# Four RMS norms of a two-layer trunk: statistics as a column per token, the first gate slot split by K, weight pieces split ahead of the residual

## The chip, the cores and the metric

The kernel runs on one core of one Trainium2 chip. The metric is the device time of one execution in microseconds (us); the list of runs before has three.

## The reference, cut to what matters

256 tokens (128 context, 128 latent) of width 1024 pass two layers. Each layer has two sub-layers, and each sub-layer begins with a norm whose result feeds every matmul after it:

```
h  = rmsnorm(x, g_norm1) * (1 + scale1) + shift1      # per token over 1024 channels
p  = h @ w_in ; four mixers A..D on slices of p ; merge with sigmoid gates
x  = x + gate1 * (merged @ w_o)
h2 = rmsnorm(x, g_norm2) * (1 + scale2) + shift2
x  = x + gate2 * swiglu(h2)        # layer 0: dense, width 3584
x  = x + gate2 * moe_swiglu(h2)    # layer 1: router, top 2 of 8 experts
rmsnorm(x, g) = x * rsqrt(mean(x*x) + 1e-6) * g
```

shift, scale and gate come from SiLU(cond) through a per-layer map `w_ada`.

## The kernel before, in words

**Layout.** Activations are kept transposed: `xT` holds the channels in 8 tiles of 128 partitions, with 256 token columns each (two groups of 128). PSUM `ps` has 8 banks of 512 columns.

**Weights.** SyncE loads slots of up to 2 MB into a ring of three (`raw`); slot s is issued when slot s-3 has been given back, for a weight slot when its last piece has been split (`lo_piece`), for a `w_ada` slot when TensorE has used it (`ada_used`). A half slot (index H) has two pieces, c_ = 0 and 1. ScalarE copies a piece into `whi` (`hi`, counted by `hi_piece`), VectorE subtracts it from the raw one into `wlo` (`lo`, counted by `lo_piece`), and TensorE does three matmuls per tile (`mm3`: hi by hi, hi by lo, lo by hi). There are four piece buffers, given back by `piece_used`.

**Order.** Each engine works through its own list, strictly in order: for every half H, ScalarE does `hi(H)` and then `task(H-1)`, VectorE `lo(H)` and then `task(H-1)`. Where H is the first half of a sub-layer (norm n = 1, 2, 3 of 0 to 3; n = 3 has no H), the order is written out by hand: ScalarE does `task(H-1)`, `hi(H,0)`, `norm_root`, `hi(H,1)`, `norm_hi`; VectorE `task(H-1)`, `norm_mean`, `lo(H,0)`, `norm_apply`, with `lo(H,1)` inside it.

**A norm.** The last task of the sub-layer before adds the residual to `xT` on VectorE (scalar_tensor_tensor on 128x128, four per pair of tiles). ScalarE squares the tiles (`square`), TensorE sums them over channels (`stat`: a matrix of ones as the stationary operand, the squares moving, 8 fp32 matmuls of 256 columns, so that each partition gets the sum of each token as a row), VectorE takes the mean (`norm_mean`), ScalarE the root (`norm_root`), VectorE the reciprocal, then for each pair of tiles `norm_unit` (x times the reciprocal root), `norm_modulate` (four instructions), and `norm_lo` after ScalarE's `norm_hi`. TensorE starts on a pair of tiles when `norm_lo` of it is done (`normed`).

**TensorE at a norm.** `stat(n)`, then the `ada` matmuls that stand before the half (two units before the feed-forward of layer 0, two before the mixer of layer 1), then filler matmuls (`keep_busy`), then the half. After piece c_ = 1 of the first half it turns the two ada rows (`turn_ada`), for which ScalarE must have copied them (`keep_ada`, which stands behind `norm_hi` in its list). In the feed-forward's first slot (`gate`) every piece holds 128 output columns and all 8 tiles of K. The mixer's first slot (`tok`) is already split by K, two tiles to a piece.

**The end of a sub-layer.** The mixer's output slot writes bank 0 to 3, two tiles to a bank; the last half of the feed-forward adds one piece to all eight tiles and then the other.

**Experts.** After norm 3 the router's matmuls wait for the router's weights, a small load that GpSimd issues at the end of the mixer; then the eight experts stream from memory for the rest of the time.

## Time and profile before

| | us |
|---|---|
| three runs: median (lowest to highest) | 1728.55 (1726.82 to 1729.73) |
| span of the profiled execution | 1723.9 |
| the execution's own time | not listed apart from the three runs; their median lies 4.65 above the span |
| TensorE busy | 1651.9 (96%) |
| VectorE, ScalarE, GpSimd busy | 705.5 (41%), 555.6 (32%), 90.4 (5%) |

The span runs from the first to the last instruction. A matmul's record overlaps the next one's, so busy time of TensorE is not a measure of its load. Norm 0 lies at 20 to 35 us, norm 1 at 284 to 303, norm 2 at 568 to 587, norm 3 at 816 to 830; the experts take the time from there on.

### The profile page before, as it was taken

Reading aid. Unit: us, or ns where it says so; the run is one execution under the profiler, and the core shown is the slowest. Engines: PE = TensorE matmul, PEld = TensorE weight load, DVE = VectorE, ACT = ScalarE, POOL = GpSimd, SP = SyncE. Lnnn points to the kernel's source line nnn. Section 1 sums busy time; section 2 is a strip of 40 time slices with the busy share of each in tenths; the row PEclk is TensorE's granted clock in tenths of the full one; section 3 lists DMA queues with packets and bytes.
Section 4 is the critical chain, followed back from the end, with each engine's and each line's share of the span. In section 5 each row is a group of like instructions: output and inputs, shape, how many; then the busy total and the mean of one; then the engine's idle time right before and its main releaser. Section 6 shows DMA issues by size and latency. Waiting matters only on the chain.

```text
span 1723.9 us, 29438 instructions
## 1 busy us (share of the span) xinstructions
PE 1651.9 (96%) x12995; PEld 1059.2 (61%) x12995; DVE 705.5 (41%) x1079; ACT 555.6 (32%) x849; POOL 90.4 (5%) x105
## 2 busy tenths in 40 slices
PE   6999999999999999999999979999999998899998
PEld 4799988998999799998756423333333332333323
DVE  3578676444444667766786120101101002011111
ACT  3544533443433445543754110111111111111111
POOL 3110032000000010013000000000000000000000
PEclk9999999999999999999999999999999999899999
DMA  9564587677766454444788999999998999999996
GB/s 354 168 225 154 195 293 239 234 277 256 261 251 222 165 178 160 159 176 156 285 325 336 387 407 415 414 411 414 406 406 353 367 398 415 408 413 414 408 416 271
DMA packets 159456, 525.44 MB, mean 305 GB/s; under 512 B 5204, under 2 KB 11570, under 8 KB 152160
## 3 DMA queue, kind: packets, MB, share of 16 engines
q1 hardware_dynamic: 157088, 519.68, 78.7%
q0 software_dynamic: 2240, 3.88, 0.9%
q8 instruction: 102, 1.67, 0.4%
q14 instruction: 26, 0.21, 0.0%
HBM read 521.80 MB, written 1.74 MB: 304 GB/s over the span
## 4 chain that ended last, share of the span: by engine, by line
PE 78%; DVE 8%; DMA 8%; ACT 2%; SPq 2%; issue 2%; POOL 1%; ACTq 0%; DVEq 0%; POOLq 0%
PE ps L1828 12%; PE ps L1830 11%; PE ps L1829 11%; PE ps L2410 11%; PE ps L2320 9%; PE ps L2315 6%; DMA raw<-in_w_e_gate_dram 3%; PE ps L2331 2%; PE ps L2307 2%; PE ps L1834 2%; DVE wlo L1161 2%; SPq L603 2%; DMA e_raw<-in_w_e_gate_dram 2%; PE ps L2247 2%; PE ps L1898 2%
## 5 line engine op out<-in xcount | busy, mean ns | idle before, releaser
L1828 PE MATMUL ps<-acts_hi,whi 128*128 128x256 f32 x1600 | 460.8, 288 | 12.2 <-DVE big L1513 4.4
L1829 PE MATMUL ps<-acts_lo,whi 128*128 128x256 f32 x1600 | 452.5, 283 | 0.0
L1830 PE MATMUL ps<-acts_hi,wlo 128*128 128x256 f32 x1600 | 452.4, 283 | 0.0
L1161 DVE TENSOR_TENSOR wlo<-raw,whi 128x1024 fp32r<-128x1024 f32 (+1 forms) x220 | 264.6, 1244 | 165.6 <-ACT whi L727 165.3
L1828 PEld LDWEIGHTS ps<-acts_hi,whi 128*128 128x128 f32 x1600 | 306.4, 192 | 32.8 <-issue 21.2
L1829 PEld LDWEIGHTS ps<-acts_lo,whi 128*128 128x128 f32 x1600 | 306.6, 192 | 0.8 <-issue 0.7
L1830 PEld LDWEIGHTS ps<-acts_hi,wlo 128*128 128x128 f32 x1600 | 306.5, 192 | 0.0
L727 ACT ACTIVATE whi<-raw 128x1024 fp32r<-128x1024 f32 (+1 forms) x220 | 220.0, 1050 | 61.3 <-PE ps L1830 24.8
L2315 PE MATMUL ps<-e_raw,KTt 128*32 128x512 f32 x384 | 167.5, 592 | 1.3 <-DMA e_raw<-in_w_e_gate_dram 0.8
L2320 PE MATMUL ps<-e_raw,KTt 128*32 128x512 f32 x1104 | 161.2, 593 | 0.0
L2410 PE MATMUL ps<-e_raw,QT 128*32 128x512 f32 x1040 | 145.5, 594 | 0.0
L2414 PE MATMUL ps<-e_raw,QT 128*32 128x512 f32 x240 | 109.0, 594 | 0.0
L1069 ACT ACTIVATE QT<-ps 128x384 f32<-128x384 f32 (+1 forms) x49 | 21.1, 431 | 245.3 <-PE ps L1834 245.1
L1756 DVE TENSOR_TENSOR big<-ps,big 96x512 f32<-96x512 f32 x12 | 13.1, 1095 | 205.6 <-PE ps L2320 205.6
L2320 PE MATMUL ps<-raw,KTt 128*32 128x512 f32 x624 | 91.5, 593 | 0.0
L2320 PEld LDWEIGHTS ps<-e_raw,KTt 128*32 128x32 f32 x1104 | 44.8, 110 | 64.6 <-issue 64.6
L2315 PE MATMUL ps<-raw,KTt 128*32 128x512 f32 x192 | 83.7, 592 | 0.5 <-DVE KTt L1756 0.5
L2410 PEld LDWEIGHTS ps<-e_raw,QT 128*32 128x32 f32 x1040 | 37.3, 110 | 76.2 <-issue 74.3
L1039 ACT ACTIVATE big<-ps 96x512 f32<-96x512 f32 (+1 forms) x35 | 20.8, 594 | 172.0 <-PE ps L2320 131.6
L1756 DVE TENSOR_TENSOR big<-big 32x512 f32<-32x512 f32 (+2 forms) x16 | 17.2, 1074 | 143.6 <-ACT big L997 143.4
L2315 PEld LDWEIGHTS ps<-e_raw,KTt 128*32 128x32 f32 x384 | 41.6, 110 | 49.4 <-issue 49.4
L997 ACT ACTIVATE big<-ps 32x512 f32<-32x512 f32 (+1 forms) x81 | 48.0, 592 | 69.4 <-PE ps L2301 39.5
(351 smaller groups left out, 2232.9 us busy)
## 6 DMA issues: line engine op xcount, KB each, us to landing
e_raw<-in_w_e_down_dram SPq DMA_DIRECT2D x38, 2048.0 KB, 18.9
e_raw<-in_w_e_gate_dram SPq DMA_DIRECT2D x36, 2048.0 KB, 16.8
e_raw<-in_w_e_up_dram SPq DMA_DIRECT2D x34, 2048.0 KB, 18.8
raw<-in_w_ada_dram SPq DMA_DIRECT2D x24, 2048.0 KB, 8.3
raw<-in_w_in_dram SPq DMA_DIRECT2D x22, 2048.0 KB, 8.1
raw<-in_w_e_up_dram SPq DMA_DIRECT2D x22, 2048.0 KB, 14.3
raw<-in_w_e_gate_dram SPq DMA_DIRECT2D x20, 2048.0 KB, 17.5
raw<-in_w_e_down_dram SPq DMA_DIRECT2D x18, 2048.0 KB, 16.3
```

The source lines that it names most:

```text
L603: sp.dma_start(e_load(kind, ch, i)[1], src)\
L727: act.activation(h, part, ACT.Copy).then_inc(hi_piece, 1)
L997: return act.activation(dst[to:to + n, :], src, ACT.Copy)
L1161: tt(w, part, h.bitcast(F32), ALU.subtract).then_inc(lo_piece, 1)
L1828: mm(out, a_hi, b_hi, start=start, stop=False, skip_group_check=shared)
L1829: mm(out, a_hi, b_lo, start=False, stop=False, skip_group_check=shared)
L1830: return mm(out, a_lo, b_hi, start=False, stop=stop, skip_group_check=shared)
L1834: return pe.transpose(out, x, ident[0:x.shape[0], 0:x.shape[0]])
L2315: ins = mm(strip(UP_PARTS[n], 3), tokens(k0 + k, n), cols(wu, k, 1), start=first and k == 0, stop=last and k == 3)
L2320: ins = mm(strip(bank, t), tokens(k0 + k, t), cols(w, k, half), start=first and k == 0, stop=last and k == 3)
L2410: ins = mm(strip(B_Y + n, t), hidden(k, t), half(k, n), start=first and k == 0, stop=last and k == (1 if n and S == 3 else 3))
L2414: ins = mm(strip(Y_PARTS[t], 3), hidden(2 + k, t), half(2 + k, 1), start=first and k == 0, stop=last and k == 1)
```

## The change

- The stationary operand of `stat` is now the squares and the moving one eight columns of ones, so a token's sum lies in its own partition: `rstd` is 2 columns and no longer 256. Mean, root and reciprocal work on 2 columns. `spread_root` brings the result back to a row for all partitions (the column, broadcast, as stationary operand, the identity moving) in PSUM, where `norm_unit` reads it.
- For norms 1 and 3 VectorE adds the first six squared tiles into two (`sum_squares`), so that TensorE has four tiles to sum and not eight. The last two tiles are squared one by one.
- The root's table is loaded ahead (`load_roots`).
- The first gate slot is split by K: each of its four pieces holds two tiles of K and all 512 output columns.
- Both pieces of the half behind a norm are split (`hi`, `lo`) ahead of the last residual; the pieces of the half after it are split inside the norm.
- The last output piece of the mixer goes to bank 4, so that tile 6 can be added while tile 7 is being made. The last half of the feed-forward finishes tile after tile.
- The filler matmuls at norms 1 and 2 are gone.

```diff
+SQUARES = (0, 4, 9, 14)
+RSTD_BANK = (3, 7, 7, 2)
...
-        rstd = big[:, 4096:4352]
+        rstd = small[:, 180:182]
...
-            elif kind in ("tok", "na_qk"):
+            elif kind in ("tok", "na_qk") or kind == "gate" and i == 0:
                 k, w, part = 2, width, whole[:, 2 * n:2 * n + 2, :]
```
ScalarE's order at a norm:
```diff
                 if n:
-                    task(H - 1)
+                    if n == 1:
+                        task(H - 1)
                     hi(H, 0)
+                    hi(H, 1)
+                    if n == 2:
+                        task(H - 1)
+                    for j in (6, 7):
+                        square_tile(n, j, *((wo_read, j - 2) if n == 1 else (ff_read, j - 2)))
+                    hi(H + 1, 0)
                     norm_root(n)
-                    hi(H, 1)
+                    hi(H + 1, 1)
```
VectorE, with its order at a norm at the end:
```diff
+            def sum_squares(n):
+                dve.wait_ge(sq_done, SQUARES[n] + 2)
+                link(tt(sq[:, 0:2, :], sq[:, 0:2, :], sq[:, 2:4, :], ALU.add))
+                dve.wait_ge(sq_done, SQUARES[n] + 3)
+                tt(sq[:, 0:2, :], sq[:, 0:2, :], sq[:, 4:6, :], ALU.add).then_inc(sq_sum, 1)
...
-                link(dve.reciprocal(rstd, rstd))
+                dve.reciprocal(rstd, rstd).then_inc(rstd_col, 1)
+                dve.wait_ge(rstd_up, n + 1)
...
-                            if k == 0:
-                                lo(H, 1)
+                            if k == 2:
+                                lo(H + 1, 0)
                         link(ins)
                         norm_modulate(n, k + 2)
+                        if n < 3 and k == 4:
+                            lo(H + 1, 1)
...
                 if n:
+                    norm_scale(n, 0, KT)
+                    if n == 1:
+                        sum_squares(n)
+                    lo(H, 0)
+                    lo(H, 1)
                     task(H - 1)
                     norm_mean(n)
-                    lo(H, 0)
                     norm_apply(n, H)
```
TensorE:
```diff
+            def spread_root(n):
+                pe.wait_ge(rstd_col, n + 1)
+                if n == 1:
+                    pe.wait_ge(mod_kept, 10)
+                for g in range(2):
+                    ins = mm(rstd_row(n)[:, tok(g)], rstd[:, g:g + 1].to_broadcast([P, P]), ident, start=True, stop=True)
+                ins.then_inc(rstd_up, 1)
```
The first gate slot on TensorE:
```diff
+                    if hh < 2:
+                        normed(1, 4 * hh + 2 * c_)
+                        for kk in range(2):
+                            k = 4 * hh + 2 * c_ + kk
+                            for j in range(4):
+                                ins = mm3(ps[:, j // 2, NT * (j % 2):NT * (j % 2) + NT], wh[:, kk, P * j:P * j + P],
+                                          wl[:, kk, P * j:P * j + P], hT_hi[:, k, :], hT_lo[:, k, :],
+                                          k == j % 2 == 0, k == KT - 1, shared=True)
...
-                                keep_busy(7, 4 if k == 2 else 3)
...
                         stat(n)
+                        spread_root(n)
                 if H:
                     for a in units_before(H):
                         ada(a)
-                if n:
-                    keep_busy(7, 6)
```

## Rows read from the trace of the kernel before

**Rows 1.** The page's head: span and instructions.
```profile
span 1723.9 us, 29438 instructions
```
**Rows 2.** TensorE's groups, 315 to 566 us: count, busy, mean ns, idle before.
```profile
L1828 PE MATMUL ps<-acts_hi,whi 128*128 128x256 f32 x630 | 180.1, 286 | 0.0
```
**Rows 3.** VectorE's timeline around norm 1: start, length, line, operation, operands.
```profile
284.11 1.13 DVE L1528 SCALAR_TENSOR_TENSOR xT<-ps,modT,xT 128x128 f32<-128x128 f32 x4 [4.63 <-PE ps L1830]
...
289.23 1.75 DVE L1216 RECIPROCAL big<-big 128x256 f32<-128x256 f32 x1
291.02 0.69 DVE L1195 TENSOR_TENSOR big<-xT,big 128x512 f32<-128x512 f32 x1
...
303.87 2.36 DVE L1161 TENSOR_TENSOR wlo<-raw,whi 128x1024 fp32r<-128x1024 f32 x2 [1.23 <-ACT whi L727]
...
319.05 0.69 DVE L1540 TENSOR_TENSOR big<-big,ps 128x512 f32<-128x512 f32 x1 [1.89 <-PE ps L1830]
```
**Rows 4.** ScalarE's timeline around norm 1.
```profile
288.16 0.42 ACT L746 ACTIVATE big<-big 128x256 f32<-128x256 f32 x1
...
301.82 1.07 ACT L766 ACTIVATE qk<-ps 128x512 f32<-128x512 f32 x2
...
313.22 0.60 ACT L906 ACTIVATE big<-ps 128x512 f32<-128x512 f32 x1 [4.14 <-PE ps L1830]
```
**Rows 5.** SyncE's queue around norm 1: time of issue.
```profile
276.01 0.37 SPq L557 DMA_DIRECT2D raw<-in_w_ff_gate_dram  x1
289.44 0.37 SPq L557 DMA_DIRECT2D raw<-in_w_ff_up_dram  x1
```
**Rows 6.** DMA issues, 270 to 300 us: size, us from issue to landing.
```profile
raw<-in_w_ff_gate_dram SPq DMA_DIRECT2D x1, 2048.0 KB, 7.7
raw<-in_w_ff_up_dram SPq DMA_DIRECT2D x1, 2048.0 KB, 13.2
```
**Rows 7.** SyncE's queue before norm 2.
```profile
559.11 0.37 SPq L557 DMA_DIRECT2D raw<-in_w_in_dram  x1
```
**Rows 8.** DMA issues, 550 to 600 us.
```profile
raw<-in_w_in_dram SPq DMA_DIRECT2D x1, 1664.0 KB, 7.9
```
**Rows 9.** VectorE's timeline around norm 2.
```profile
566.06 4.23 DVE L1557 SCALAR_TENSOR_TENSOR xT<-ps,modT,xT 128x128 f32<-128x128 f32 x16 [6.98 <-PE ps L1830]
...
575.44 0.69 DVE L1195 TENSOR_TENSOR big<-xT,big 128x512 f32<-128x512 f32 x1
...
587.94 1.96 DVE L1161 TENSOR_TENSOR wlo<-raw,whi 128x832 fp32r<-128x832 f32 x2 [1.07 <-ACT whi L727]
```
**Rows 10.** ScalarE's timeline around norm 2.
```profile
586.05 1.07 ACT L766 ACTIVATE qk<-ps 128x512 f32<-128x512 f32 x2
```
**Rows 11.** TensorE's timeline around norm 2.
```profile
586.69 1.14 PE L1834 MATMUL ps<-consts,qk 128*128 128x128 f32 x8 [0.26 <-ACT qk L766]
...
589.02 0.46 PE L1828 MATMUL ps<-whi,acts_hi 128*128 128x416 f32 x1 [0.33 <-DVE wlo L1161]
```
**Rows 12.** TensorE's timeline behind norm 3.
```profile
821.27 3.92 PE L2209 MATMUL ps<-consts,modT 128*128 128x128 f32 x32
825.86 1.03 PE L2215 MATMUL ps<-big,qk 128*8 128x256 f32 x4 [0.66 <-DMA qk<-in_shape_consts_dram]
...
834.54 0.37 PE L2234 MATMUL ps<-qk,ones 128*128 128x8 f32 x2
```
**Rows 13.** ScalarE's timeline behind norm 3.
```profile
835.05 0.20 ACT L985 ACTIVATE qk<-qk 128x2 f32<-128x2 f32 x1 [1.16 <-DVE qk L1616]
```
**Rows 14.** ScalarE's timeline around norm 0.
```profile
34.63 1.69 ACT L727 ACTIVATE whi<-raw 128x832 fp32r<-128x832 f32 x2 [1.64 <-DMA raw<-in_w_in_dram]
```
**Rows 15.** TensorE's timeline in the experts: matmuls after idle time.
```profile
868.06 0.50 PE L1828 MATMUL ps<-whi,xe_hi 128*128 128x512 f32 x1 [3.19 <-DVE KTt L1780]
...
1007.52 4.00 PE L2345 MATMUL ps<-raw,KTt 128*32 128x512 f32 x30
...
1037.09 8.87 PE L2345 MATMUL ps<-e_raw,KTt 128*32 128x512 f32 x32 [5.34 <-DMA e_raw<-in_w_e_gate_dram]
```

More of the change, by code:

```diff
@@ L741, in square, with square_tile, load_roots @@
                 act.activation(sq[:, 2 * p:2 * p + 2, :], xT[:, 2 * p:2 * p + 2, :], ACT.Square).then_inc(sq_done, 1)
+            def square_tile(n, j, ready, count):
+                act.wait_ge(ready, count)
+                act.activation(sq[:, j, :], xT[:, j, :], ACT.Square).then_inc(sq_done, 1)
+            def load_roots():
+                act.activation(small[:, 191:192], ones[:, 0:1], ACT.Sqrt)
             def norm_root(n):
@@ L901, in ff_task @@
                 q = hh % 2
-                if kind == "gate":
+                if kind == "gate" and hh:
                     act.wait_ge(piece_used, 2 * (FF[hh] + 1))
-                    if ch:
-                        act.wait_ge(ff_hid_done, 2 * ch - 1 + q)
-                    act.activation(ff_act[:, q, :], ps[:, q, :], ACT.Silu).then_inc(ff_act_done, 1)
+                    for q in (0, 1) if hh == 1 else (q,):
+                        if ch:
+                            act.wait_ge(ff_hid_done, 2 * ch - 1 + q)
+                        act.activation(ff_act[:, q, :], ps[:, q, :], ACT.Silu).then_inc(ff_act_done, 1)
                 if kind == "up":
@@ L913, in ff_task @@
                         .then_inc(ff_hi, 1)
+                if hh == FFN_HALVES - 2:
+                    load_roots()
                 if hh == FFN_HALVES - 1:
-                    for p in range(4):
+                    for p in range(3):
                         act.wait_ge(ff_read, p + 1)
@@ L944, in _ @@
                 if n:
-                    task(H - 1)
+                    if n == 1:
+                        task(H - 1)
                     hi(H, 0)
+                    hi(H, 1)
[4 more added lines that the diff above has]
+                    hi(H + 1, 0)
                     norm_root(n)
-                    hi(H, 1)
+                    hi(H + 1, 1)
                 else:
-                    for c_ in range(2):
+                    for c_ in range(2) if not (H and norm_before(H - 1)) else ():
                         hi(H, c_)
@@ L958, in _ @@
             task(HALVES - 1)
+            for j in (6, 7):
+                square_tile(3, j, wo_read, 5 + j - 2)
             norm_root(3)
@@ L1574, in _ @@
                 if H and not n:
-                    if H not in (MIX[0][8], MIX[1][8]):
+                    if H not in (MIX[0][8], MIX[1][8]) and not norm_before(H - 1):
                         for c_ in range(2):
@@ L2107, in mixer_half @@
                         bank = h - M_O if kind == "out" else h % 4
+                        if h == M_HALVES - 1 and c_:
+                            pe.wait_ge(mod_kept, 10)
+                            bank = 4
                         for k in range(KT):
@@ L2136, in ff @@
                         pe.wait_ge(mod_kept, max(done) + 1)
+                if hh == FFN_HALVES - 1:
+                    pe.wait_ge(lo_piece, 2 * FF[hh] + 2)
+                    for j in range(KT):
+                        for c_ in range(2):
+                            _, wh, wl = piece(FF[hh], c_)
+                            x = 4 * (ch % 2) + 2 * q + c_
+                            ins = mm3(ps[:, 4 + j // 2, NT * (j % 2):NT * (j % 2) + NT],
+                                      wh[:, 0, P * j:P * j + P], wl[:, 0, P * j:P * j + P],
+                                      br_hi[:, x, :], br_lo[:, x, :], False, c_ == 1, shared=True)
+                            if j == KT - 1:
+                                ins.then_inc(piece_used, 1)
+                        if j in (1, 3, 5):
+                            ins.then_inc(ff_sum, 1)
+                    return
                 for c_ in range(2):
@@ L2145, in ff @@
                                       wh[:, 0, P * j:P * j + P], wl[:, 0, P * j:P * j + P],
-                                      br_hi[:, x, :], br_lo[:, x, :], first and j % 2 == 0, last, shared=True)
-                            if last and j in (1, 3, 5):
-                                ins.then_inc(ff_sum, 1)
+                                      br_hi[:, x, :], br_lo[:, x, :], first and j % 2 == 0, False, shared=True)
                     else:
@@ L2174, in _ @@
             ada(2)
+            spread_root(0)
             turn_ada(2)
@@ L2201, in _ @@
                 t, half = res_part(n)
+                if n == 1:
+                    spread_root(3)
                 if n >= 6:
```

72 lines of the change are left out of this document (39 added, 33 removed).

## The prediction

> **What bounds the kernel now.** I read the page's head first, then TensorE's groups in the feed-forward, then the timelines of VectorE, ScalarE and SyncE around each norm with the landing times of the loads, and last what TensorE waits for behind norms 0 and 3. The span is 1723.9 us [rows 1]; the median of the three runs lies 4.65 above it, and I carry that difference unchanged.
>
> The reader is to see four different norms. In the feed-forward TensorE has no idle time at all (0.0 before the 630 groups of three) [rows 2], so what norm 1 gives back shifts all that follows. Norm 1 is a chain from engine to engine: the last mixer matmul ends just before VectorE's residual at 284.11, `norm_unit` starts at 291.02 [rows 3], ScalarE comes to the ada rows at 301.82, and the first gate slot is finished when SiLU starts on its second half, at 313.22 [rows 4]. Norm 2 looks alike: residual at 566.06, `norm_unit` at 575.44 [rows 9], ada rows at 586.05 [rows 10], the second tok half on TensorE at 589.02 [rows 11]. Norm 0 is not what its followers wait for: the copy of the first weight piece waits for its load until 34.63 [rows 14]. Norm 3 is not either: the router's matmuls at 825.86 wait for a load that was issued when the mixer ended [rows 12].
>
> **The change part by part, norm 1.** The new order puts a load on the chain. VectorE now has both `lo` of the first gate half ahead of the last residual, in a strict list. They need ScalarE's copies, and these need the slot, which is issued at 276.01 [rows 5] (the change leaves its trigger, the split of the last mixer piece, alone) and lands 7.7 later [rows 6]: 283.7. One copy is 1.69/2 for 832 columns [rows 14], so 1.04 for 1024: 284.75. Two `lo` in a row take 2.36 [rows 3]: 287.1. Only then come the residuals of tiles 6 and 7, 1.13 for four [rows 3]: 288.25, against 285.24 before. So the separate bank for the last output piece, which would let tile 6 be added 2.9 earlier, is worth nothing: the work that hides it is those two `lo`; without them it would take 0.56 off.
>
> From there the new statistics count. Square of one tile 0.42 (a ScalarE instruction of that size) [rows 4]: 288.7. Two matmuls with a 128x128 fp32 stationary operand and eight moving columns, 0.37 each at most [rows 12]: 289.4. The first two tiles, the sums of VectorE and tile 6 are done earlier, while TensorE and VectorE wait. Mean, root and reciprocal on two columns about 0.2 each, by ScalarE's 0.20 on 128x2 [rows 13]; a reciprocal of 256 columns was 1.75 [rows 3]. That makes 290.0. `spread_root` is not in the trace; its form is that of the gate broadcast, 32 instructions in 3.92 [rows 12], so four are 0.49 at the least, and eight turns seen from ScalarE's row to their end took 1.14 [rows 11], the most; I take 0.65, nearest to the identical form. `norm_unit` at 290.7. Reading the row from PSUM costs nothing: 0.69 with a PSUM operand and 0.69 without [rows 3]. The chain gains 0.3 here. The table load ahead of time is inside this: the root had to wait for it, now the load stands beside TensorE's last output matmuls.
>
> Inside the norm each engine does what it did: one `lo` (now that of the next half) stands ahead of the last pair, as before. So ScalarE comes to the ada rows 301.82 - 291.02 = 10.8 later, at 301.5. This is where the split by K is partly lost. The two ada units start after the spread; 16 matmuls of their form (32 stationary columns, 512 moving) are 16 x 4.00/30 = 2.1 [rows 15], so they end by 294.9. The first two pieces need pairs 0 and 1 only and take 2 x 2.9 (half of the 5.83 below each): 300.7. But then TensorE stands at `turn_ada` until ScalarE has passed `norm_hi` and copied the rows. The turns are over 586.69 + 1.14 - 586.05 = 1.65 (less the overlap of the last) after the copies start [rows 10, 11]: 303.15. Then the second half of the slot, 319.05 - 313.22 = 5.83 [rows 3, 4]: 309.0. Before: 313.2. **Norm 1 gives 4.2.** In the old form a whole slot and a quarter of a piece followed the last pair; now half a slot does, and the turns.
>
> What the new waits hold up: `spread_root` waits for the reciprocal ahead of both ada units, and the up slot's load is issued when the first is used. It was issued at 289.44 [rows 5] and will be at 290.7 + 2.1 = 292.8. With its 13.2 to landing [rows 6] it is there at 306.0, its first piece is split 2.2 later (one copy, one `lo`) at 308.2, and TensorE wants it at 309.0. So this costs nothing, by 0.8.
>
> **Norm 2.** The tok slot is issued at 559.11 [rows 7] and lands 7.9 later [rows 8]: 567.0. A copy of 0.85 [rows 14], two `lo` of 1.96 [rows 9]: 569.8. Only now the sixteen residuals, 4.23 [rows 9]: 574.05, where they ended at 570.29. That the feed-forward now finishes its first tiles 2 us earlier is hidden behind the same `lo`; without them the residual would end about 569.2. Here all eight tiles are summed (no sums on VectorE): square 0.42, TensorE still on tile 6, then 0.7: 575.65. Three narrow steps and the spread, 1.3: 577.0 against 575.44 [rows 9], 1.5 later. The ada rows follow at 587.6, the turns end at 589.2, and the second tok half starts there and not at 589.02 [rows 11]: its copies and `lo` no longer stand behind the ada rows, which gives 1.3 back. **Norm 2 costs 0.2 to 0.4**; I take 0.3.
>
> **Norms 0 and 3.** Nothing. At 0 `norm_unit` moves by about a microsecond under the wait for the load [rows 14]; at 3 the whole norm is some 3 us shorter under the wait for the router [rows 12]. If those covers were gone, that is what they would give.
>
> **Sum.** 4.2 - 0.3 = 3.9 off the span: 1720.0. With 4.65 around it 1724.65, say 1724.7 (-0.22%). About 0.2%, 3.5 us, is what a measurement can tell from no change, so the likeliest case lies on that edge. Bounds: each spread 0.49 to 1.14, thrice; the two-column steps 0.15 to 0.42; a landing up to 1 us earlier or later moves its norm by as much. Together 1721.5 to 1727.
>
> **A rule that speaks against it.** TensorE's granted clock survived 3.19 us without work (the next 512-column matmuls came at full rate) and did not survive 5.34: 32 matmuls then took 8.87, where 30 took 4.00 [rows 15]. With the fillers gone, TensorE stands idle for 3 to 3.5 us ahead of the sums at both norms (at norm 2 from about 568.2 to the first square, 569.8 + 1.06 + 0.6 = 571.5) and for 1 to 3 ahead of the turns. The Trainium skill (TensorE: Matmul & The Clock Gate, "Why this matters for your kernels") asks for no such gaps between bursts of matmuls and says that the clock falls to its lower level after one. By the rows the gaps are nearer to the one that did no harm; by the rule the clock would fall, and the time would be that of the third rival.
>
> **The rivals.** *The weights are no brake.* If the two slots were there 3.5 us (norm 1) and 5 us (norm 2) earlier, residuals would follow TensorE at once: `norm_unit` at 287.2 and 571.9, another 3.5 and 5.2: about 1716. The landings of 7.7 and 7.9 [rows 6, 8] speak against it; a part of it (a faster order inside the norm, turns that don't hold) would give 1718 to 1721.
> *The slots come later.* Each microsecond of landing now is one of residual; and beyond 0.8 the up slot is late too. 3 to 4 us in all take the gain away: 1728.5. For it: 13.2 for the up slot [rows 6].
> *The clock falls at the norms.* One fall costs 8.87 - 32 x 4.00/30 = 4.6: 1729.3, the same as before. A fall at both is 9.2: 1733.9, slower. It turns the sign as soon as it costs more than 3.9 and is measurably slower from 7.4, so two are needed. Against it: the idle gap of 3.19 [rows 15].
>
> **How the numbers follow.** Forecast 0.53 (1724.7), more gain 0.19 (1716 to 1721), late slots 0.10 (1728.5), one fall 0.09 (1729.3), two falls or another loss 0.09 (1734). Of the forecast's own range, 1721.5 to 1727, 0.31 lies below 1725.1 and 0.22 above. Faster 0.31 + 0.19 = 0.50; same 0.22 + 0.10 + 0.09 = 0.41; slower 0.09. The range 1718.5 to 1730 leaves out the slow end, 0.09, and half of the greater gain.
>
> **What would show it.** VectorE's residual at norm 1 starting about 287 behind two `lo`, and at norm 2 about 570; a reciprocal of 0.2 and a gap of 0.6 behind it; the gate slot's SiLU at 309; TensorE waiting for ScalarE's ada rows at both norms; router matmuls still behind their load. I am wrong if residuals start at the last matmul, if the granted clock shows 1.2 GHz at a norm, or if SiLU behind norm 1 starts before 307 or after 311.

## The result, and the profile after

The changed kernel takes 1731.26 us (median of 20 runs, 1727.29 to 1733.85); the kernel before, on the same chip, 1728.28 (20 runs, 1726.82 to 1730.77). The ratio is 1.0013, 95% interval 1.0007 to 1.0019: some 2.2 us slower, within the 0.2% that the prediction counts as no change, and on the other side of the forecast of 1724.7, above the top of its range, 1730. The ratios here and below leave out two executions far outside all others, one of E4 (9386 us, counted in its 11 runs) and one of the kernel before (1869 us).

The profiled execution after took 1729.73 us, 1.83 of them around its span. In every later profile 1.8 to 2.0 us lie around the span, so the profiled execution before took some 1725.8 us: a quick one of its kernel, and the 4.65 us that the prediction put around it was mostly that. Its mean granted clock is 0.992, where 89 later executions of that kernel lie at 0.986 to 0.991. The stages compared below are hardly touched by this, since they are differences inside one execution.

The page's head after, which answers to [rows 1]:

```profile
span 1727.9 us, 29437 instructions
```

VectorE around norm 1 after (start, length, line, operation, operands, idle time before and what ended it), against [rows 3]. L1193 are the lower pieces (`lo`), L1572 the residual of the last output piece, L1215 mean, L1235 `norm_unit`:

```profile
288.15 2.36 DVE L1193 TENSOR_TENSOR wlo<-raw,whi 128x1024 fp32r<-128x1024 f32 x2 [4.96 <-ACT whi L735]
290.43 1.12 DVE L1572 SCALAR_TENSOR_TENSOR xT<-ps,modT,xT 128x128 f32<-128x128 f32 x4
293.45 0.16 DVE L1215 TENSOR_SCALAR small<-ps 128x2 f32<-128x2 f32 x1 [1.90 <-PE ps L1961]
293.88 0.17 DVE L1257 RECIPROCAL small<-small 128x2 f32<-128x2 f32 x1 [0.27 <-ACT small L763]
295.36 0.69 DVE L1235 TENSOR_TENSOR big<-xT,ps 128x512 f32<-128x512 f32 x1 [1.31 <-PE ps L1971]
```

TensorE in the same stretch: statistics, spread of the root, the two ada units. The last output matmul starts at 285.96.

```profile
286.08 0.95 PE L1961 MATMUL ps<-ones,big 128*128 128x8 f32 x8
291.54 1.88 PE L1961 MATMUL ps<-ones,big 128*128 128x8 f32 x8 [4.50 <-ACT big L754]
294.10 1.22 PE L1971 MATMUL ps<-consts,small 128*128 128x128 f32 x4 [0.69 <-DVE small L1257]
295.25 5.54 PE L1949 MATMUL ps<-raw,cond 128*32 128x512 f32 x32
```

ScalarE there, against [rows 4] (copies of the gate pieces, ada rows, SiLU), then SyncE's issues and the landings of the two slots, against [rows 5, 6]:

```profile
287.06 2.00 ACT L735 ACTIVATE whi<-raw 128x1024 fp32r<-128x1024 f32 x2 [4.75 <-DMA raw<-in_w_ff_gate_dram]
...
306.15 1.07 ACT L783 ACTIVATE qk<-ps 128x512 f32<-128x512 f32 x2
...
313.72 1.09 ACT L925 ACTIVATE big<-ps 128x512 f32<-128x512 f32 x2 [3.31 <-PE ps L1881]
```

```profile
278.19 0.37 SPq L565 DMA_DIRECT2D raw<-in_w_ff_gate_dram  x1
298.95 0.37 SPq L565 DMA_DIRECT2D raw<-in_w_ff_up_dram  x1
...
raw<-in_w_ff_gate_dram SPq DMA_DIRECT2D x1, 2048.0 KB, 8.9
raw<-in_w_ff_up_dram SPq DMA_DIRECT2D x1, 2048.0 KB, 7.7
```

Norm 2 after, VectorE and then TensorE, against [rows 9, 11]; the last feed-forward matmul starts at 568.47:

```profile
567.41 1.96 DVE L1193 TENSOR_TENSOR wlo<-raw,whi 128x832 fp32r<-128x832 f32 x2 [7.68 <-ACT whi L735]
569.29 4.22 DVE L1602 SCALAR_TENSOR_TENSOR xT<-ps,modT,xT 128x128 f32<-128x128 f32 x16
577.48 0.16 DVE L1215 TENSOR_SCALAR small<-ps 128x2 f32<-128x2 f32 x1 [3.98 <-PE ps L1961]
...
579.39 0.69 DVE L1235 TENSOR_TENSOR big<-xT,ps 128x512 f32<-128x512 f32 x1 [1.31 <-PE ps L1971]
```

```profile
571.12 6.32 PE L1961 MATMUL ps<-ones,big 128*128 128x8 f32 x32 [2.38 <-ACT big L749]
...
590.62 1.14 PE L1885 MATMUL ps<-consts,qk 128*128 128x128 f32 x8 [1.42 <-ACT qk L783]
591.52 0.44 PE L1879 MATMUL ps<-whi,acts_hi 128*128 128x416 f32 x1
```

The windows around norms 0, 1 and 2 after (stretch; its length, busy time of PE, PEld, DVE, ACT, POOL; granted clock of TensorE, DMA share, GB/s). Before, the granted clock is 1.00 in all seven.

```profile
16.00:24.00 8.00, 6.88 (x57) 5.21 (x54) 0.00 (x0) 5.64 (x10) 0.00 (x0) 0.92 1.05 386
24.00:32.00 8.00, 7.91 (x40) 4.43 (x41) 1.89 (x5) 1.15 (x4) 0.00 (x0) 0.66 1.05 393
44.00:52.00 8.00, 6.72 (x27) 6.33 (x27) 4.34 (x5) 3.18 (x5) 2.60 (x6) 0.79 0.85 255
288.00:296.00 8.00, 3.78 (x16) 2.91 (x20) 4.37 (x9) 3.99 (x7) 6.04 (x11) 0.56 0.83 154
296.00:304.00 8.00, 8.00 (x59) 4.32 (x52) 7.66 (x20) 1.89 (x3) 0.00 (x0) 0.80 0.49 169
568.00:576.00 8.00, 5.62 (x33) 5.36 (x32) 5.51 (x18) 3.49 (x7) 0.00 (x0) 0.76 0.00 0
576.00:584.00 8.00, 7.31 (x43) 3.43 (x43) 4.80 (x14) 1.94 (x4) 0.00 (x0) 0.60 0.02 3
```

Three things are to be seen. First, the residual starts 4.5 us behind the last matmul at norm 1 (290.43 against 285.96), behind two `lo` that waited for a load; at norm 2 it starts at 569.29, behind two `lo` as well. Second, TensorE's granted clock falls to 1.2 GHz at norms 0, 1 and 2, where it had stayed at 2.4. The last eight statistics of norm 1 then take 1.88 us, twice the 0.95 of the first eight; the spread takes 1.22, and 32 matmuls of ada 5.54 where they took 3.64 before. Third, behind `norm_unit` norm 1 is faster than it was: 18.36 us to SiLU (295.36 to 313.72), 22.20 before.

The same marks in all profiles give this table (in columns: the new form of the statistics, 8 moving columns of ones; in rows: the old one, 256 moving columns; us; norm 1: start of the last mixer matmul to the SiLU that starts when the gate slot's last matmul is done, the first of two where the slot is split by K; norm 2: start of the last feed-forward matmul to the last matmul of the second mixer). The feed-forward between them is 254.7 long everywhere but in one run, named below. The fourth column adds the differences of both norms to the kernel before; the last is what the ratio says (times 1728.5).

| kernel | norm 1 | norm 2 | both, against before | measured, with 95% interval |
|---|---|---|---|---|
| before | 29.43 | 248.05 | 0 | 0 |
| changed | 27.76 | 249.91 | +0.2 | +2.2 (1.2 to 3.3) |
| E1 fillers at norms 1, 2 | 26.67 | 250.23 | -0.6 | +3.6 (2.1 to 5.2) |
| E2 norm 0 as before | 26.26 | 250.10 | -1.1 | -1.4 (-3.1 to 0.5) |
| E3 before without fillers | 31.22 | 247.97 | +1.7 | +5.2 (3.1 to 7.3) |
| E4 before, split by K | 28.21 | 247.97 | -1.3 | 0 (-1.6 to 1.6) |
| E5 before, norm 0 in columns | 29.42 | 248.01 | 0 | +0.9 (-0.7 to 2.4) |
| E6 norms 0 and 2 in rows, residual first at 2 | 26.21 | 247.65 | -3.6 | -4.1 (-6.0 to -2.1) |
| E7 residual first, norm 0 as before | 24.56 | 246.40 | -6.5 | -5.9 (-8.0 to -3.8) |
| E8 before, split by K, late turns | 23.74 | 247.96 | -3.0 (2.8 given back between) | -2.6 (-4.1 to -1.2) |
| E9 fillers in the first slot | 27.74 | 251.77 | +2.0 | +1.6 (0 to 3.1) |
| E10 norm 2 in rows, residual first there | 27.64 | 247.67 | -2.2 | -1.0 (-2.6 to 0.5) |
| E11 residual first | 24.56 | 248.13 | -4.8 | -6.6 (-8.6 to -4.3) |
| E12 E7 and early split at norm 0 | 24.57 | 246.40 | -6.5 | -5.9 (-8.0 to -3.8) |
| E13 E11 and reciprocal first | 23.22 | 246.67 | -7.6 | -7.4 (-9.7 to -5.2) |
| E14 E13 with norm 0 as before | 23.50 | 247.16 | -6.8 | -6.6 (-8.8 to -4.5) |
| E15 E13 and early split | 23.20 | 248.29 | -6.0 | -6.7 (-9.0 to -4.5) |
| E16 E14 and early split | 24.93 | 246.16 | -6.4 | -7.4 (-9.7 to -5.2) |

For most kernels the two norms of one profile give what the medians give, to within 2 us. For E1, E3 and the changed kernel the medians are 2 to 4 us higher than the two norms say.

### The profile page after: what moved, and what is told of

Read it like the earlier page. It is cut to its first block, busy times and chain, and to the rows that moved or that the text cites. A ratio compares the mean times of both kernels' runs of the same rounds, so it can differ in the third digit from the quotient of the medians.

```text
span 1727.9 us, 29437 instructions
## 1 busy us (share of the span) xinstructions
PE 1652.1 (96%) x12985; PEld 1062.4 (61%) x12985; DVE 700.6 (41%) x1083; ACT 555.1 (32%) x856; POOL 90.3 (5%) x105
## 4 chain that ended last, share of the span: by engine, by line
PE 77%; DVE 8%; DMA 8%; SPq 3%; ACT 2%; issue 2%; POOL 1%; ACTq 0%; DVEq 0%; POOLq 0%
PE ps L1879 11%; PE ps L1881 11%; PE ps L1880 11%; PE ps L2490 11%; PE ps L2400 9%; PE ps L2395 6%; SPq L611 3%; PE ps L1885 3%; PE ps L2387 2%; DVE wlo L1193 2%; PE ps L2411 2%; PE ps L1949 2%; DMA e_raw<-in_w_e_gate_dram 2%; DMA raw<-in_w_e_gate_dram 2%; PE ps L2327 2%
## 5 line engine op out<-in xcount | busy, mean ns | idle before, releaser
L1193 DVE TENSOR_TENSOR wlo<-raw,whi 128x1024 fp32r<-128x1024 f32 (+1 forms) x220 | 264.5, 1243 | 175.9 <-ACT whi L735 175.7
L1101 ACT ACTIVATE QT<-ps 128x384 f32<-128x384 f32 (+1 forms) x49 | 21.1, 430 | 245.8 <-PE ps L1885 245.7
```

The lines of the kernel that those rows point to most:

```text
L1193: tt(w, part, h.bitcast(F32), ALU.subtract).then_inc(lo_piece, 1)
```

## The experiments

**Fillers, and norm 0.** E1 is the changed kernel with fillers at norms 1 and 2:

```diff
 def stat(n):
+    if n == 2:
+        keep_busy(2, 5)
     for k in ...:
+        if n == 1 and k == 6:
+            keep_busy(6, 9)
 def spread_root(n):
+    if n in (1, 2):
+        keep_busy(6 if n == 1 else 2, 2)
```

Expected:

> The changed kernel with filler matmuls (128x256, to banks nobody reads) put back where TensorE waits at norms 1 and 2: nine between the first and the last squares of norm 1, five ahead of norm 2's statistics, two ahead of each spread of the root. Clock theory (the changed kernel loses time because TensorE falls to its lower level at the norms): the granted clock stays at 1.0 from 288 to 300 and from 572 to 584 us; the last statistics of norm 1 take about 0.95 us and not 1.88, those of norm 2 about 3.5 and not 6.3, and the time falls by 3 to 4 us, to about 1727.5 us; what was lost at norm 0 stays lost. Landing theory (the weights split ahead of the residual hold the chain, whatever the clock): norm_unit moves by under 0.3 us at both norms and the time stays at 1731.3 us.

Measured: 1731.56 us (12 runs), ratio 1.0021 (1.0012 to 1.0030): no gain. At norm 1 the fillers did hold the clock in the profiled execution, and that brought 1.1 us there; at norm 2 it fell all the same, 3.5 us into the statistics (at 572.3), and the fillers ahead of the spread ran at the lower level:

```profile
288.00:296.00 8.00, 7.33 (x58) 4.00 (x56) 5.62 (x19) 3.51 (x6) 3.50 (x6) 1.00 0.74 100
...
568.00:576.00 8.00, 7.13 (x44) 6.42 (x45) 3.58 (x15) 4.39 (x8) 0.00 (x0) 0.77 0.00 0
```

So the clock theory is right about a row and wrong about the size: at norm 1 the fall is worth 1.1 us (27.76 to 26.67), a third of the 3 to 4 that were expected of both norms. What the fall costs at norm 2 E1 does not show. Its statistics took 4.40 us there and not 6.32, but the slot landed later (the residual 2.2 us behind the last matmul, 0.8 in the changed kernel), and the fillers ahead of the spread, 2.05 us long, held it up: 2.33 us from the reciprocal to `norm_unit`, 1.48 in the changed kernel. This execution was also the quickest of E1's twelve (1727.53), 4 us under their median, so its stages do not stand for the median.

E2 is the changed kernel with norm 0 alone in the old form (`ones` held, 256 moving columns, a row of 256 for the root, no spread).

Expected:

> The changed kernel with the statistics of norm 0 alone in the old form (a matrix of ones held, 256 moving columns, the root as a row of 256, no spread by TensorE). Clock theory: the granted clock stays at 1.0 from 20 to 32 us and from 44 to 52 us, the second half of the first token slot ends near 49.3 us and not at 51.5, and the time falls by about 2.2 us, to 1729.1 us. Rival (the second token half is slow for another reason, such as its weights): it ends near 51.5 us still, and the time stays at 1731.3 us.

Measured: 1726.75 us (12 runs, 1723.01 to 1731.43), ratio 0.9992 (0.9982 to 1.0003). The clock stayed at full rate up to 38 us, and then fell while the first token half ran (to 42), not behind the wait near 45, so the second half ended in time. More came back than expected, 3.6 us by the ratios; what norm 0 has to do with it is taken up with E9 to E16.

E3 is the kernel before without the four `keep_busy(7, ...)` of norms 1 and 2.

Expected:

> The kernel before with the filler matmuls of norms 1 and 2 taken out and nothing else changed. Clock theory: the granted clock falls below 1.0 at norms 1 and 2 here too, ada's 3.64 us becomes over 5, and the time rises by 1 to 3 us, to 1729.3 to 1731.3 us. If it is the changed kernel's 8-column statistics and not the missing fillers that let the clock fall: no fall, 1728.3 us.

Measured: 1734.23 us (6 runs), ratio 1.0030 (1.0018 to 1.0042). The fillers of the kernel before earned their place: without them norm 1 is 1.8 us longer, all of it behind `norm_unit`, where the gate slot's matmuls run at the lower level (granted clock 0.50 from 296 to 304). With rows the clock held at norm 2 until 581.4, behind `norm_unit`, and that stage is as long as before.

**The split by K alone.** E4 is the kernel before with the first gate slot split by K, and its four pieces' splits placed as the change places them:

```diff
-elif kind in ("tok", "na_qk"):
+elif kind in ("tok", "na_qk") or kind == "gate" and i == 0:
     k, w, part = 2, width, whole[:, 2 * n:2 * n + 2, :]
...
 norm_root(n)
 hi(H, 1)
+if n == 1:
+    hi(H + 1, 0)
+    hi(H + 1, 1)
```

Expected:

> The kernel before with only the first gate slot split by K (its four pieces' splits placed as the change places them, the fillers inside that slot gone, all statistics, orders and the other fillers as before). Prediction's step: TensorE starts on the gate slot as soon as the first two tiles of the normed activations are there and no longer waits out the ada rows in its middle, SiLU comes near 309 us and not at 313.2, and the time falls by about 4 us, to 1724.3 us. Rival (the up slots and their loads set the pace of what follows): SiLU earlier, the end of the feed-forward stage where it was, 1728.3 us.

Measured: 1729.98 us (11 runs), ratio 1.0000 (0.9991 to 1.0009). By the profile norm 1 is 1.2 us shorter. TensorE waits 2.53 us for ScalarE's ada rows, and the clock falls behind that wait (granted 0.79 from 304 to 312):

```profile
305.53 1.97 PE L1842 MATMUL ps<-consts,qk 128*128 128x128 f32 x8 [2.53 <-ACT qk L766]
```

E8 moves those transposes behind the slot's last matmul:

```diff
-if c_ == (hh == 0):
-    for a in units_before(FF[hh]):
+if hh == 1 and c_ or hh > 1 and c_ == 0:
+    for a in units_before(FF[hh - 1 if hh == 1 else hh]):
         turn_ada(a)
```

Expected:

> The kernel before with the first gate slot split by K, and the transposes of its two ada rows moved behind the slot's last matmul, so that TensorE does not wait for ScalarE in the middle of the slot. By the profiles the split brings 1.2 us with a fall of the clock at 305 us and 2.9 without; without the wait there is no idle time for the clock to fall behind, SiLU comes 26 us or less after the last matmul of the mixer and not 29.3, and the time falls by 3 to 4 us, to about 1725 us. Rival (DVE sets the pace in the slot, the wait of TensorE is cover): SiLU stays 26.5 to 28 us behind, 1727 to 1729 us.

Measured: 1726.98 us (11 runs), ratio 0.9985 (0.9976 to 0.9993). SiLU comes 23.74 us behind the last matmul, 5.7 sooner than before, and 2.8 of it are given back at once, between SiLU and the end of the feed-forward (257.50 instead of 254.7): the turns take 1.03, and then the up slot's lower piece is late by 1.62.

```profile
307.89 1.03 PE L1842 MATMUL ps<-consts,qk 128*128 128x128 f32 x8
...
310.55 0.39 PE L1836 MATMUL ps<-acts_hi,whi 128*128 128x256 f32 x1 [1.62 <-DVE wlo L1165]
```

**Norm 0 alone, norm 2 alone.** E5 is the kernel before with norm 0 in columns (8-column statistics, two columns for the root, spread by TensorE), E6 the changed kernel with norms 0 and 2 as before (at norm 2 rows, residual first, fillers back; the early tiles of the feed-forward stay), E10 the same with norm 2 alone.

Expected of E5:

> The kernel before with the statistics of norm 0 alone made the new way (8-column statistics, root of a column, spread by TensorE); everything after the first token slot as before. If the form of norm 0 is what the changed kernel loses (its undoing took 4.5 us off the median): 1730.5 to 1732.5 us, and the granted clock falls between 20 and 50 us. Prediction's step (hidden by the first weights' landing): 1728.5 us, and a fall near 46 us no more often than in the kernel before.

Measured: 1729.86 us (12 runs), ratio 1.0005 (0.9996 to 1.0014). The clock fell near 25 and near 46 us, but near 46 it falls in E3 and E4 too, whose norm 0 is the old one.

Expected of E6:

> The changed kernel with norms 0 and 2 as before (statistics in rows, residual ahead of the weights' lower pieces, fillers back at norm 2); norm 1, the gate slot split by K and the last output piece's bank as changed. By the profiles norm 2 as changed costs 1.9 to 2.2 us from the end of the feed-forward stage to the end of the second mixer (250 against 248 us), so against the run with norm 0 alone as before (1726.75 us) this takes 2 us off: about 1724.8 us. Rival (only the clock's falls here and there decide, and what a stage gains is given back): 1726.8 us.

Measured: 1724.45 us (8 runs), ratio 0.9976 (0.9965 to 0.9988): as expected.

Expected of E10:

> The changed kernel with norm 2 alone as before (rows, residual first, fillers). By the stages of the profiles norm 2 as changed costs 1.9 to 2.2 us: about 1729.2 us against the changed kernel's 1731.3, and 247.7 us from the end of the feed-forward stage to the end of the second mixer against 249.9. Against the run with norms 0 and 2 as before (1724.45) it differs in norm 0 alone: if the form of norm 0 costs 2 us or more, 1726.5 us or more; if it costs nothing, about 1724.5.

Measured: 1727.29 us (11 runs), ratio 0.9994 (0.9985 to 1.0003). Norm 2 is 247.67 long as expected, and the time falls by 3 us by the ratios, a little more than the stage. So norm 2, in the order and with the statistics of the change, costs 2 to 3 us.

**The order.** E11 is the changed kernel with one thing turned round: at norms 1 and 2 the residual goes ahead of the weights' lower pieces. E7 is the same with norm 0 as before.

```diff
 # VectorE
-lo(H, 0)
-lo(H, 1)
 task(H - 1)          # the residual
 norm_mean(n)
+lo(H, 0)
 norm_apply(n, H)     # lo(H, 1) behind its first norm_lo
 # ScalarE
-hi(H, 0)
-hi(H, 1)
 square_tile(n, 6), square_tile(n, 7)
-hi(H + 1, 0)
+hi(H, 0)
 norm_root(n)
+hi(H, 1)
+hi(H + 1, 0)
 hi(H + 1, 1)
```

Expected of E7:

> The changed kernel with norm 0 as before and, at norms 1 and 2, the residual ahead of the weights' lower pieces (statistics still in columns, no fillers). Landing theory (the splits ahead of the residual hold the chain): norm_unit comes 1.5 to 2 us sooner after the last matmul at norm 2 and at norm 1, of which one lower piece of 1.0 to 1.2 us, now inside the norm, is given back; 0.5 us at norm 1 and 1 us at norm 2 in all, about 1725.3 us against 1726.75. Clock theory (the statistics at the lower level set norm_unit): norm_unit gains under 0.5 us and the time is 1726.8 us or more.

Measured: 1722.76 us (6 runs), ratio 0.9966 (0.9954 to 0.9978): more than the 1.4 us off E2 that were expected, 4.5 by the ratios.

Expected of E11:

> The changed kernel with the residual ahead of the weights' lower pieces at norms 1 and 2, nothing else (norm 0 as changed). Landing theory: mixer's end to SiLU 24.5 us and not 27.8, feed-forward's end to the second mixer's end 246.4 and not 249.9, and the time falls by 6 us or more, to about 1725 us, though the statistics stay in columns and no filler is put back. If the form of norm 0 costs nothing: as the run with norm 0 as before and this order, 1722.8 us. Clock theory: 1730 to 1731 us.

Measured: 1723.01 us (6 runs), ratio 0.9962 (0.9950 to 0.9975): 8.8 us under the changed kernel by the ratios, with its statistics in columns at all four norms, without a filler. VectorE around norms 1 and 2 in E11 (L1578 and L1608 are the residuals, L1197 the lower pieces, L1239 `norm_unit`; the last mixer matmul starts at 284.96, the last of the feed-forward at 564.27):

```profile
282.40 0.61 DVE L1578 SCALAR_TENSOR_TENSOR xT<-ps,modT,xT 128x128 f32<-128x128 f32 x2 [0.22 <-PE ps L1890]
285.27 0.61 DVE L1578 SCALAR_TENSOR_TENSOR xT<-ps,modT,xT 128x128 f32<-128x128 f32 x2 [2.27 <-PE ps L1890]
287.04 0.16 DVE L1219 TENSOR_SCALAR small<-ps 128x2 f32<-128x2 f32 x1 [1.15 <-PE ps L1970]
287.31 1.22 DVE L1197 TENSOR_TENSOR wlo<-raw,whi 128x1024 fp32r<-128x1024 f32 x1
288.45 0.16 DVE L1261 RECIPROCAL small<-small 128x2 f32<-128x2 f32 x1
289.93 0.69 DVE L1239 TENSOR_TENSOR big<-xT,ps 128x512 f32<-128x512 f32 x1 [1.32 <-PE ps L1980]
...
560.34 1.13 DVE L1608 SCALAR_TENSOR_TENSOR xT<-ps,modT,xT 128x128 f32<-128x128 f32 x4 [4.81 <-PE ps L1890]
561.71 1.13 DVE L1608 SCALAR_TENSOR_TENSOR xT<-ps,modT,xT 128x128 f32<-128x128 f32 x4 [0.25 <-PE ps L1890]
563.15 1.13 DVE L1608 SCALAR_TENSOR_TENSOR xT<-ps,modT,xT 128x128 f32<-128x128 f32 x4 [0.31 <-PE ps L1890]
564.59 1.13 DVE L1608 SCALAR_TENSOR_TENSOR xT<-ps,modT,xT 128x128 f32<-128x128 f32 x4 [0.31 <-PE ps L1890]
568.47 0.16 DVE L1219 TENSOR_SCALAR small<-ps 128x2 f32<-128x2 f32 x1 [2.75 <-PE ps L1970]
...
570.95 0.69 DVE L1239 TENSOR_TENSOR big<-xT,ps 128x512 f32<-128x512 f32 x1 [1.32 <-PE ps L1980]
```

Here two parts of the change begin to work that had lain idle. Tile 6 is added at 282.40, while TensorE still makes tile 7: that is the separate bank of the last output piece. At norm 2 twelve of the sixteen residuals start before the last matmul does (from 560.34, which is 3.9 ahead of it): that is the feed-forward finishing tile after tile. In the changed kernel all sixteen came from 569.29 on, behind two `lo` that began at 567.41. `norm_unit` comes 4.97 us behind the last matmul at norm 1 and not 9.40, and 6.68 at norm 2 and not 10.92. Some of it goes back, since a `lo` now stands inside the norm: 19.59 from `norm_unit` to SiLU instead of 18.36. The second stage is 248.13 long and not the 246.4 that was expected and that E7 has: from 584.5 to 587.9 the clock fell once more, in the second token half. The clock still falls at both norms, and the time falls nevertheless.

The Trainium skill ("TensorE: Matmul & The Clock Gate", "Architectural detail: the array is 16× 32×32, not 1× 128×128") states that VectorE's queue is strictly first in, first out, which is what the two rows at 288.15 and 290.43 after show: a residual whose data are ready stands behind two subtractions that wait for a load.

E13 then puts the reciprocal ahead of the first `lo`, which VectorE does while TensorE spreads the root; E14 is E13 with norm 0 in rows; E15 and E16 are these two with the second token half split earlier at norm 0, and two fillers in the rest of the wait there; E12 is E7 with the same early split and fillers; E9 is the changed kernel with four fillers in that wait.

```diff
 dve.reciprocal(rstd, rstd).then_inc(rstd_col, 1)
+if n in (1, 2):
+    lo(H, 0)
 dve.wait_ge(rstd_up, n + 1)
```

Expected of E9:

> The changed kernel with four filler matmuls (about 1.85 us) in TensorE's wait of 2.15 us ahead of the second half of the first token slot, nothing else. Theory that norm 0's part of the loss is the fall of the clock behind that wait (near 46 us, seen in two of three profiles with column statistics at norm 0 and in three of seven with rows): no fall there, the second half at full speed, 1.0 to 1.5 us off the median, about 1730 us. Rival (norm 0's form costs nothing, what differs is scatter of the runs): 1731.3 us.

Measured: 1729.88 us (11 runs), ratio 1.0009 (1.0000 to 1.0018). No fall near 46, and the way from the first token matmul to the last of the mixer is 245.06 us where it is 247.62 in the changed kernel; the time lies 0.7 lower by the ratios, which the intervals do not tell from nothing. At norm 2 this execution met a longer fall than the one above, and the stage took 251.77 us:

```profile
569.12 7.00 PE L1961 MATMUL ps<-ones,big 128*128 128x8 f32 x32 [3.58 <-ACT big L749]
```

Expected of E12:

> Norm 0 in rows, residual first at norms 1 and 2, the split of the second token half ahead of the second half of norm 0's products, and two fillers in what is left of the wait there. The wait of 2.15 us ahead of the second token half shrinks to about 1, no fall of the clock near 46 us: 1 to 2 us off the run without the last two (1722.8), about 1721.3 us. Rival (the wait ahead of the second token half is cover for what follows): 1722.8 us.

Measured: 1721.96 us (6 runs), ratio 0.9966 (0.9954 to 0.9978), the ratio of E7. The early split did not show in the time.

Expected of E13:

> The changed kernel with the residual first at norms 1 and 2 and, new, the reciprocal ahead of the first lower piece, which DVE then does while TensorE spreads the root. Norm 0 in columns, the wait ahead of the second token half left open. Reciprocal about 1 us sooner at each norm, norm_unit 4.0 us and not 4.97 after the last matmul at norm 1: 1 to 2 us off the run with the order alone (1723.0), about 1721.5 us. Rival (the lower piece then runs into norm_unit): 1723 us.

Measured: 1721.54 us (5 runs), ratio 0.9957 (0.9944 to 0.9970). Norm 1 is 1.3 us shorter than in E11, as expected; the time, 0.9 lower by the ratios, is inside the intervals:

```profile
288.53 0.17 DVE L1261 RECIPROCAL small<-small 128x2 f32<-128x2 f32 x1 [0.27 <-ACT small L763]
288.61 1.20 DVE L1197 TENSOR_TENSOR wlo<-raw,whi 128x1024 fp32r<-128x1024 f32 x1
289.74 0.68 DVE L1239 TENSOR_TENSOR big<-xT,ps 128x512 f32<-128x512 f32 x1
```

Expected of E14:

> The same with norm 0 in rows. If the form of norm 0 costs what four pairs say (1.8 us on the mean, from 4.5 to none): 1 to 3 us under the run before it in this list. If it costs nothing: within 0.7 us of it.

Measured: 1721.97 us (6 runs), ratio 0.9962 (0.9949 to 0.9974).

Expected of E15:

> Norm 0 in columns as in the first of these four, with the split of the second token half ahead of the second half of norm 0's products and two fillers in what is left of the wait. No fall of the clock near 46 us, about 1 us less to the second half: 1 to 2 us under the first of the four. If norm 0's form costs only by that fall, this one equals the next within 0.7 us.

Measured: 1722.45 us (6 runs), ratio 0.9961 (0.9948 to 0.9974).

Expected of E16:

> Norm 0 in rows, with the early split and the two fillers. If norm 0's form costs by the fall behind the wait alone: equal to the run before it. If the form costs by itself (the statistics at the lower level hold norm_unit beyond the first weights): 1 to 2 us less. About 1720 us.

Measured: 1721.47 us (5 runs), ratio 0.9957 (0.9944 to 0.9970).

These four differ by less than their intervals, some 2 us to either side: within that, neither the form of norm 0 nor the wait ahead of the second token half is seen to move the time of this version. E13 is the smallest edit of the changed kernel among them, and it beats both kernels: 0.43% under the one before, 0.56% under the one after by their ratios.

## Why the prediction was wrong

**The clock at the norms.** The step that failed is the choice on the clock: "by the rows the gaps are nearer to the one that did no harm". The gaps were put at 3 to 3.5 us and came out at 4.50 at norm 1 and 2.38 at norm 2. The clock fell at both: 1.9 us into the first, and 1.1 us behind the second, inside the statistics. At norm 0 it fell inside the statistics too, with no gap in them.

The row behind the choice was one outcome of two. The 3.19 us without work stand ahead of a group of expert matmuls, in code that the change leaves alone. In seven of the eighteen profiles, those of the kernels before and after among them, the clock held there; in eleven it fell, between 1.1 us ahead of the gap's end and 1.5 behind it, as in E4, where matmuls of 0.39 us then take 0.63:

```profile
867.96 0.50 PE L1836 MATMUL ps<-whi,xe_hi 128*128 128x512 f32 x1 [3.19 <-DVE KTt L1788]
868.30 0.39 PE L1837 MATMUL ps<-wlo,xe_hi 128*128 128x512 f32 x1
...
868.85 0.63 PE L1836 MATMUL ps<-whi,xe_hi 128*128 128x512 f32 x1
```

At norm 2 the form of the statistics tells more than the gap. In all eleven profiles with 8-column statistics there the clock fell, from the wait ahead of them (E9) to 1.5 us behind them, in seven of these (E7, E11 to E16) with no gap ahead of them; in none of the seven with rows did it fall there.

The rule of the Trainium skill ("TensorE: Matmul & The Clock Gate", "Why this matters for your kernels") that the prediction weighed against these rows asks for no idle gaps of that kind between bursts of matmuls and has the clock fall to its lower level after one. At norm 1 the trace agrees with it: 4.50 us without work, and a fall. At norms 2 and 0 the measurements decide: the outcome was the rule's, but with 2.38 us without work, and with none in the statistics of norm 0.

The third rival thus happened, but its price was mis-sized: it took 4.6 us for a fall, from a stretch in which the matmuls were the chain. At norm 1 the fall cost 1.1 to 1.3.

**Norm 1 gives 4.2.** It gave 1.7 (29.43 to 27.76). Behind `norm_unit` the working held: ada rows 10.79 later (10.8 said), turns behind them, the second half at 307.69, SiLU 18.36 after `norm_unit` (18.3 said). The miss lies ahead of it: 9.40 us from the last matmul where 6.9 was said. Of these 2.5, 1.2 are the landing (8.9 after the issue, not 7.7 [rows 6]: the residual 4.5 behind the last matmul and not 3.3), and 1.3 lie between residual and `norm_unit`, where TensorE's rows are at the lower level: 1.88 for eight statistics, a gap of 1.31 for the spread where 0.6 was said. E1, whose clock stays up there, needs 3.69 for that part and not 4.93. In the part that held, luck had a share. TensorE was to wait for ScalarE's ada rows and did not: behind ada matmuls at the lower level, its first half of the slot lasted until 306.74, and the rows were being copied from 306.15. The up slot was issued at 298.95, where 292.8 was said, but landed after 7.7 us and not 13.2 [rows 6], and so was in time.

**Norm 2 costs 0.3.** It cost 1.9, and 2.1 and 3.7 in two other executions of its form (E2, E9); 2.2 with E1's fillers. The landing came sooner (6.7 and not 7.9 [rows 8]), so the residual stood 0.8 behind the last matmul and not 1.9:

```profile
raw<-in_w_in_dram SPq DMA_DIRECT2D x1, 1664.0 KB, 6.7
```

But from there to `norm_unit` 10.1 us passed where 7.2 was said: 32 statistics of 8 columns took 6.32, and `stat` was to end 0.7 behind the last square. That 0.7 is the term that was mis-sized: at the full clock such statistics take 3.7 to 3.8 (E5's at norm 0, E7's at norm 2), so about 2.5 of the 2.9 us is the lower level, an estimate from these rows. (The prediction's terms for the end of `stat`, 574.05, 0.42 and 0.7, add up to 575.17; it writes 575.65.) Behind `norm_unit` 12.13 us to the second tok half, 12.2 said.

**Norms 0 and 3 nothing.** True of norm 3 (26.27 us from the last mixer matmul to the first expert's, 26.26 after). Of norm 0 it is not settled: the first token matmul came 0.6 later, and the second token half was slowed by a fall near 46 us, 1.5 us from the first token matmul to the last of the mixer (247.62, 246.08 before). That way is 247.2 to 247.6 in the seven profiles with this fall and 245.7 to 246.1 in the seven without it or fillers. But the fall stands in four of six profiles with columns and in three of seven with rows that have the wait of 2.15 us and no filler in it.

**The sum.** By the ratio the change costs 2.2 us where 3.9 were to be gained. Of these 6.1, 2.5 lie at norm 1 and 1.6 at norm 2; where the other 2.0 lie stays open.

**The separate bank and the early tiles.** That both lie hidden behind the two `lo` was right, and the prediction priced what they would give without: 0.56 at norm 1 and an end of the residual about 569.2 at norm 2. It looked for the cure in earlier weights (first rival, 3.5 and 5.2 us, 1716) and found that the landings speak against it. The cure was in the order, which needs no earlier landing: with the residual first the weights arrive under the statistics. E11 and E13 took 4.2 to 5.7 us off the way to `norm_unit` at each norm, near the rival's 3.5 and 5.2, and gave some of it back: 1.1 to 1.2 at norm 1, and at norm 2, where 238.99 us lay between `norm_unit` and the last mixer matmul, 1.0 in E7 (239.95) but 2.5 in E11 and E13 (241.4), whose clock fell once more in the second token half.

**What the parts are worth, then.** The statistics in columns: little at norm 2, where pairs of runs show it. With the residual first, `norm_unit` at norm 2 comes 6.45 and 6.68 us behind the last matmul with columns (E7, E11) and 6.83 with rows (E6, E10). The split by K: 1.2 by its profile and nothing by the medians in the kernel before, 2.6 with the turns moved. Splitting ahead of the residual: by the profiles it cost 5 us (the changed kernel's +0.2 against E11's -4.8, E2's -1.1 against E7's -6.5), by the ratios 8.8 and 4.5, and so ate the gain of all else. With the order turned round the other parts leave 6 to 7 us.

**What stays open.** The stages of norms 1 and 2 give +0.2 for the changed kernel, the medians +2.2. Pairs that differ only in the form of norm 0 (columns less rows, by the ratios) give 3.6 us (changed kernel and E2), 3.1 (E10 and E6) and 0.9 (E5 and the kernel before), but -0.7, -0.9 and +0.7 with the residual first at both norms. One profile each doesn't show where those 3 us lie, nor that they are norm 0's.

The clock falls at other places from execution to execution, in the experts too: the stretch behind the first expert's matmul, in code that is the same, took 881.7 to 884.3 us in the seven profiles whose clock held behind the 3.19 us, and 884.0 to 888.5 in the eleven where it fell. The kernels before and after are both among the seven. The time of a whole execution goes with its mean granted clock (correlation 0.7 over 89 executions of the kernel before, 0.85 in E1 and in E2), and the changed kernel's 20 executions lie at 0.978 to 0.983. So the falls may be part of the 2 to 3 us. Their total alone does not settle it: E1 and E2 have the same clock (median 0.9835 in both), and their medians lie 4.8 us apart. More profiles of one kernel were not taken.

## What to carry to other kernels

In a strict queue, an instruction that waits for a transfer belongs behind whatever is ready sooner and feeds the critical chain: moving weights' splits "out of the way" to a place ahead of the residual cost as much as all other parts of this change brought, until the order was turned round. When statistics are made cheaper, look at what TensorE does in the time that is left; where a chain leads through short matmuls, their price at the lower clock is the one to reckon with. And a gain measured inside one stage is worth what the next slot can take: 5.7 us at SiLU became 2.6 in the time, since 1.0 of turned rows and 1.6 of waiting for the up slot's weights then stood in the way.

## What the runs showed of the hardware

- TensorE need not be idle by its records for its clock to fall (the ends of matmul records are modelled). At norm 0 after, 32 statistics with 8 moving columns fill 20.18 to 24.96 us without a gap in the records, the last one before them, 1.11 us, ending at 18.33; the granted clock is down from about 22.6, and stands at 0.66 over a stretch in which PE counts as busy 7.91 of 8 us. It fell between 22 and 27 us in all eight profiles with columns at norm 0 and in none of the ten with rows. In E11 such statistics follow the feed-forward's matmuls at norm 2 without a gap, and the clock fell at 567.4.

```profile
20.18 4.78 PE L1961 MATMUL ps<-ones,big 128*128 128x8 f32 x32
```
```profile
564.27 0.28 PE L1890 MATMUL ps<-acts_hi,wlo 128*128 128x256 f32 x1
564.39 4.04 PE L1970 MATMUL ps<-ones,big 128*128 128x8 f32 x32
```

- A gap of 2.15 us ahead of the second token half was followed by a fall in some executions and not in others, with the same code (not in the kernel before, but in E3 and E4, whose norm 0 is the same): in seven of thirteen profiles. At a gap of 3.19 us in the experts it fell in eleven of eighteen. Whether such a gap does harm can't be read from one profile.
- Filler matmuls of 256 columns, nine in a wait of 4.5 us, kept the clock at full rate at norm 1 in the one profile of E1; five ahead of 8-column statistics did not at norm 2.
